# A third weight buffer for the experts of a hybrid backbone step, experts in threes, empty experts at positions 3 and 4

## The chip, the core and the metric

The kernel runs on one core of a Trainium2 chip. That core has TensorE (matrix products), VectorE, ScalarE, GpSimd (called POOL in the rows) and SyncE (SP in the rows, which here only issues DMA transfers), an on-chip memory of 128 partitions, accumulators (PSUM, `ps` in the rows) and 16 DMA engines to and from the chip's main memory. The engines run side by side and wait for each other through semaphores. The metric is the device time of one execution in microseconds (us), the median of several runs.

## What is computed

One inference step of a model with two layers. Context tokens (128) and latent tokens (256) make three tiles of 128 tokens. Each layer has attention (differential attention in the first, neighbourhood attention in the second) and then a mixture of experts. All is in 32-bit floats. Cut to the mixture:

```python
def hier_moe(h, w_rg, b_rg, w_re, b_re, w_gate, w_up, w_down):
    xt = h.reshape(B * T, D)                                  # D = 1024
    g_sel = jnp.argmax(xt @ w_rg + b_rg, -1)                  # 1 of 4 groups
    e_logits = (xt @ w_re + b_re).reshape(n, 4, 8)
    top_v, top_i = lax.top_k(e_in_group, 2)                   # 2 of its 8 experts
    gates = jax.nn.softmax(top_v, -1) * p_g
    ...
    def one_block(args):                                      # tokens of one expert
        hb = jax.nn.silu(xb @ w_gate[e]) * (xb @ w_up[e])     # 1024 -> 512
        return (hb @ w_down[e]) * w[:, None]                  # 512 -> 1024
```

Every token goes to two of 32 experts, so 768 pairs of a token and an expert are worked through in each layer. An expert that got no token does nothing.

## The kernel before

The program is written engine by engine, with the order of each engine's instructions by hand. Attention streams its weights through six slots of 1 MB (`raw`, slots 0 to 5 of `ring`). The mixture that follows is the part the change touches.

**Blocks.** The tokens of an expert are cut into blocks of 32 (`BLK`). A block is four steps: GpSimd gathers its 32 token rows from main memory into `xg` (L530) and VectorE turns them into `xs` (L1480); TensorE multiplies by gate and up (`gate_up`, L1032, in two halves); ScalarE takes the Silu (L720), VectorE the product (L1485), TensorE turns it (L1039) and multiplies by down (L1050); VectorE copies the result to `yo` (L1493) and GpSimd scatters it to main memory (L540). There is one `xg`, one `xs` and one `yo`. A gather is issued when the tile before has been turned, and a result is copied when the store before has landed. The number of blocks per expert is only known at run time, so TensorE runs a loop over blocks inside a loop over experts.

**Routing.** VectorE and small products on TensorE choose the experts and write a table `tabi` on chip: the list of used experts (`T_LIST`; the two experts of token 0 come first, the others by number), the running sum of blocks (`T_CUM`), the counts. Every engine reads numbers from that table into its registers (`table`, L291).

On these inputs the router uses 22 experts with 37 blocks in layer 0, in the order of the list 3, 4, 2, 1, 1, 2, 4, 2, 2, 2, 1, 1, 2, 1, 1, 1, 2, 1, 1, 1, 1, 1 blocks, and 19 experts with 36 blocks in layer 1: 2, 2, 1, 1, 1, 1, 1, 1, 3, 1, 6, 2, 1, 4, 1, 1, 1, 5, 1. Loads and positions are counted from 0 here.

**Weights.** An expert has six chunks of 1 MB: four of gate and up, two of down. `ring` has 12 slots, two buffers of six: one is `raw`, the other lies over tiles of attention that are free by then (`qkv`, `hT`). SyncE issues the chunks of one expert after the other (`load`, L376). Loads 0 and 1 go out before the routing has ended, since the experts of token 0 are known first. Each later chunk waits until TensorE has read the same slot of the expert two positions earlier (`taken`), and until the chunk before it in the same slot place has landed, so that up to six are under way.

**Pairs.** [...] If the number of used experts is odd, one empty expert is added at the end: a dummy of one block, which reads old weights and whose result goes to spare rows. SyncE raises the landing semaphores by hand for it.

## Time and profile before

| | us |
|---|---|
| median of 3 runs | 1508.82 (1507.54 to 1511.47) |
| the profiled execution | 1507.88 |
| its span, first to last instruction | 1505.7 |
| TensorE busy with matmuls | 1110.1 (74%) |
| VectorE / ScalarE / GpSimd busy | 380.5 / 183.8 / 223.6 |
| mixture of layer 0, first gate and up to last block | about 385 to 748 |
| mixture of layer 1 | about 1123 to 1466 |

Times of rows count from the start of the span. A busy share over the whole span says little here, since the mixture's limit changes between transfers and TensorE with the number of blocks of an expert; the rows of stretches and the dated rows of issues and Silus are what to read.

### The profile page before, as it was taken

The numbers are of one execution on the slowest core, as the hardware profiler recorded it, in microseconds if no ns is written. First come the engines' busy times: TensorE is split into PE (matmuls) and PEld (weight loads), VectorE is DVE, ScalarE is ACT, GpSimd is POOL, SyncE is SP. The second block draws the span as 40 slices with busy tenths as digits, with TensorE's granted clock in tenths as the row PEclk, the third lists the DMA queues.
The fourth block names the chain that finished last, engine by engine and source line by source line (L and its number), as shares of the span: only waits on it lengthen the run. The fifth ranks groups of instructions, "written<-read, shape, count | busy, mean of one in ns | idle before, by whom it ended". The sixth has DMA issues, their size and how long they took to land.

```text
span 1505.7 us, 26053 instructions
## 1 busy us (share of the span) xinstructions
PE 1110.1 (74%) x9618; PEld 586.0 (39%) x9619; DVE 380.5 (25%) x905; ACT 183.8 (12%) x488; POOL 223.6 (15%) x424
## 2 busy tenths in 40 slices
PE   3899988796686776765529998999637557877660
PEld 1333344443343443332214444775424223444330
DVE  0021037586111111000061112325841001111017
ACT  0110036100000000000030003441000000000000
POOL 0000003100232232211101000000003112323130
PEclk9999999895898998778659999898759679999795
DMA  8876880139479999999875422001288999699923
GB/s 318 289 264 245 344 347 1 56 140 364 187 297 418 378 416 416 416 416 417 323 273 154 126 98 98 1 1 69 93 335 346 417 416 415 232 417 371 417 70 124
DMA packets 83424, 396.12 MB, mean 263 GB/s; under 512 B 14900, under 2 KB 15060, under 8 KB 55224
## 3 DMA queue, kind: packets, MB, share of 16 engines
q1 hardware_dynamic: 62624, 349.77, 58.2%
q0 software_dynamic: 13728, 43.13, 8.5%
q10 hardware_dynamic: 7032, 2.71, 0.7%
q8 instruction: 23, 0.38, 0.1%
q14 instruction: 17, 0.14, 0.0%
HBM read 378.97 MB, written 16.72 MB: 263 GB/s over the span
## 4 chain that ended last, share of the span: by engine, by line
PE 42%; DMA 34%; issue 10%; DVE 9%; ACT 3%; DVEq 1%; POOLq 1%; SPq 0%; POOL 0%; ACTq 0%
DMA ring<-in_w_up_dram 22%; PE ps L785 14%; PE ps L1032 9%; PE ps L942 6%; PE ps L1050 4%; DMA ring<-in_w_down_dram 4%; DMA xg<-xmod,idx 2%; PE ps L912 2%; DMA ring<-in_w_gate_dram 2%; DMA x<-in_x_sample_dram 1%; PE ps L761 1%; PE ps L879 1%; PE ps L886 1%; POOLq L439 1%; PE ps L897 1%
## 5 line engine op out<-in xcount | busy, mean ns | idle before, releaser
L1032 PE MATMUL ps<-ring,xs 128*32 128x256 f32 x4736 | 319.4, 425 | 135.7 <-DMA ring<-in_w_up_dram 92.9
L1032 PEld LDWEIGHTS ps<-ring,xs 128*32 128x32 f32 x4736 | 178.3, 120 | 268.8 <-issue 192.4
L785 PE MATMUL ps<-ring,hT 128*128 128x512 f32 x576 | 255.0, 602 | 5.8 <-ACT hT L615 4.2
L1050 PE MATMUL ps<-ring,hm 128*32 128x256 f32 x2368 | 162.1, 418 | 32.6 <-ACT hm L723 27.1
L785 PEld LDWEIGHTS ps<-ring,hT 128*128 128x128 f32 x576 | 110.0, 193 | 149.6 <-issue 141.5
L1050 PEld LDWEIGHTS ps<-ring,hm 128*32 128x32 f32 x2368 | 73.4, 117 | 96.4 <-ACT hm L723 42.2
L1485 DVE TENSOR_TENSOR hp<-sg,ps 128x128 f32<-128x128 f32 x74 | 21.3, 288 | 343.9 <-ACT sg L720 343.9
L720 ACT ACTIVATE sg<-ps 128x128 f32<-128x128 f32 x74 | 20.5, 278 | 618.1 <-PE ps L1032 618.1
L1493 DVE COPY yo<-ps 128x256 f32<-128x256 f32 x74 | 31.4, 425 | 245.4 <-DMA ybuf<-yo,idy 147.7
L942 PE MATMUL ps<-ring,qT 128*128 128x512 f32 x192 | 85.1, 604 | 3.0 <-DVE qT L1304 1.8
L530 POOL DMA_INDIRECT xg<-xmod,idx x78 | 77.4, 992 | 62.4 <-POOL idx L527 62.4
L540 POOL DMA_INDIRECT ybuf<-yo,idy x74 | 73.9, 998 | 60.8 <-POOL idy L537 60.0
L527 POOL COPY idx<-toki 128x1 int32 (+1 forms) x78 | 14.3, 184 | 350.8 <-DVE xs L1480 287.1
L1039 PE MATMUL ps<-cst,hp 128*128 128x128 f32 x74 | 25.6, 347 | 54.2 <-DVE hp L1485 52.8
L942 PEld LDWEIGHTS ps<-ring,qT 128*128 128x128 f32 x192 | 36.8, 194 | 48.7 <-issue 45.1
L671 ACT ACTIVATE hT<-ps,negm 128x384 f32<-128x384 f32 (+1 forms) x96 | 48.0, 506 | 62.1 <-DVE negm L1230 33.1
L761 PE MATMUL ps<-ring,cond 128*32 128x512 f32 x384 | 51.3, 666 | 2.0 <-DMA ring<-in_w_ada_dram 2.0
L1039 PEld LDWEIGHTS ps<-cst,hp 128*128 128x128 f32 x74 | 10.7, 144 | 95.3 <-DVE hp L1485 95.3
L1230 DVE TENSOR_REDUCE negm<-ps 128x2 f32<-128x768 f32 (+1 forms) x48 | 37.2, 778 | 38.5 <-PE ps L886 26.7
L653 ACT ACTIVATE qkv<-ps 128x1024 f32<-128x1024 f32 x18 | 18.4, 1024 | 232.6 <-PE ps L785 232.6
L912 PE MATMUL ps<-qkv,hT 128*128 128x64 f32 (+1 forms) x240 | 45.8, 319 | 0.0
L879 PE MATMUL ps<-kT,qT 64*128 64x384 f32 (+1 forms) x192 | 42.3, 527 | 4.0 <-ACT hT L671 2.3
(253 smaller groups left out, 839.7 us busy)
## 6 DMA issues: line engine op xcount, KB each, us to landing
ring<-in_w_gate_dram SPq DMA_DIRECT2D x82, 1024.0 KB, 15.5
ring<-in_w_up_dram SPq DMA_DIRECT2D x82, 1024.0 KB, 15.6
ring<-in_w_down_dram SPq DMA_DIRECT2D x82, 1024.0 KB, 15.6
ring<-in_w_ada_dram SPq DMA_DIRECT2D x48, 1024.0 KB, 7.9
ring<-in_w_qkv_a_dram SPq DMA_DIRECT2D x12, 1024.0 KB, 5.3
ring<-in_w_qkv_b_dram SPq DMA_DIRECT2D x12, 1024.0 KB, 13.4
modb<-mdram POOLq DMA_DIRECT2D x12, 512.0 KB, 7.8
qkv<-ybuf SPq DMA_DIRECT2D x6, 1024.0 KB, 8.4
```

The costliest lines, as they stand in the source:

```text
L530: pool.indirect_dma_start(out=xg[:, :], out_offset=None, in_=xmod.rearrange("r (j w) -> (r j) w", j=G), in_offset=bass.IndirectOffsetOnAxi ...
L540: pool.indirect_dma_start(out=ybuf.rearrange("r (j w) -> (r j) w", j=G), out_offset=bass.IndirectOffsetOnAxis(ap=idy[:, 0:1], axis=0), in_ ...
L671: ins = act.activation(e[:, h, 0:n], ps[:, 2 * (u % 2) + h, 0:n], ACT.Exp, bias=negm[:, u % 2, h:h + 1], accum_out=sums[:, t % 2, h, u % P ...
L761: ins = mm(ps[j * BLK:(j + 1) * BLK, ADA_BANK[i], :], cond[:, k, :], raw[:, n % RING, j * 512:(j + 1) * 512], start=False, stop=(k == KD - 1))
L785: ins = mm(ps[:, 2 * t + hf, :], lhs[:, k, t * P:(t + 1) * P], raw[:, slot, kk * D + hf * 512:kk * D + (hf + 1) * 512], start=(k == 0), st ...
L879: ins = mm(ps[:, 2 * (u % 2) + h, 0:keys[t]], qT[HD * h:HD * (h + 1), j, t * P:(t + 1) * P], kT[HD * h:HD * (h + 1), j, key0[t]:key0[t] + ...
L912: ins = mm(tile_ps(3)[:, lo:lo + w], probT[u % 2][:, h, i * P:(i + 1) * P], values(t, i, lo, lo + w), start=(i == 0), stop=(i == nk - 1))
L942: ins = mm(ps[:, 2 * t + hf, :], oT[:, k, t * P:(t + 1) * P], raw[:, n % RING, kk * D + hf * 512:kk * D + (hf + 1) * 512], start=(k == 0), ...
L1032: ins = mm(ps[j * BLK:(j + 1) * BLK, 1, 0:W].rearrange("p (a n) -> p a n", a=2), xs[:, k, :], w[:, :, at:at + FW], start=(k == 0), stop=(k ...
L1039: nc.tensor.transpose(ps[:, 3, 0:P], hp[:, :], ident).then_inc(ht_done[l], 1)
L1050: ins = mm(ps[j * BLK:(j + 1) * BLK, 5, 0:WD], hm[:, 2 * c + q, :], ring[:, slot + GU + c, q * D + j * WD:q * D + (j + 1) * WD], start=(c ...
L1230: v.tensor_reduce(negm[:, u % 2, :], sc[:, :, 0:n], AX, ALU.max, negate=True).then_inc(negm_rdy[l], 1)
```

## The change

`ring` gets a third buffer of six slots. It lies over `qT`, `kT`, `kctx`, `vctx` and `o`, which attention leaves idle, and over `rt`, the workspace of the routing. TensorE's loop body holds three experts, with the buffers in the order second, first, third (`BASE`). The number of positions is filled up to a multiple of three by empty experts, which stand at positions 3 and 4 and not at the end: with 22 and 19 experts there are two of them in each layer. They have one block each and wait for no load of their own.

Load 2 now goes out before the loop of loads, once the routing has left its workspace (`rt_free`) and the token rows are stored. Each later load waits until the expert three positions earlier has been read; a real expert from 3 on stands `shift` = 2 positions later than its number. Tables for the landing value (`T_LAND`) and the buffer (`T_BASE`) of a position are added, and the routing computes the number of triples, the number of dummies and the shifted sums. The core of the diff:

```diff
+BUFS = 3
-NB = (NT * P * TOPK + NE * (BLK - 1)) // BLK
+NB = (NT * P * TOPK + NE * (BLK - 1)) // BLK + BUFS + 1
-HALVES = 2
+BASE = (RING, 0, 2 * RING)
...
-        (ring,) = overlay([("ring", [P, 2 * RING, CH], F32)])
+        (ring,) = overlay([("ring", [P, BUFS * RING, CH], F32)])
...
                 for i in range(2):
-                    load(i, picks[i], None)
+                    load(i, picks[i], BASE[i], None)
 
                 sp.wait_ge(tab_rdy[l], 1)
-                n_load = table(sp, T_NLD, 3, NE)
+                n_load = table(sp, T_NLD, BUFS + 1, NE)
                 n_blk = table(sp, T_NBLK, 24, NB)
-                with sp.Fori(2, n_load) as i:
-                    load(i, table(sp, T_LIST + i, 0, NE - 1), table(sp, T_CUM + i, 0, NB))
+                shift = table(sp, T_SHIFT, 0, BUFS)
+                sp.wait_ge(xmod_w[l], 16 * NT)
+                sp.wait_ge(rt_free[l], 1)
+                load(2, table(sp, T_LIST + 2, 0, NE - 1), BASE[2], None)
+                with sp.Fori(BUFS, n_load) as i:
+                    at = i + shift
+                    load(i, table(sp, T_LIST + i, 0, NE - 1), table(sp, T_BASE + at, 0, 2 * RING),
+                         table(sp, T_CUM + at - 1, 0, NB))
...
-                for s in range(RING):
-                    sp.sem_inc(moe_land[l][s], 16)
...
+                mm(ps[:, 3, NE:2 * NE], rt[0:NE, 1700:1700 + P], rt[0:NE, 1440:1440 + NE], start=True, stop=True)
...
-                with pe.Fori(0, n_act // HALVES) as pair:
-                    for half in range(HALVES):
-                        at = pair * HALVES + half
-                        landed = at * 16 + 16
+                with pe.Fori(0, n_trip) as trip:
+                    for turn in range(BUFS):
+                        at = trip * BUFS + turn
+                        landed = table(pe, T_LAND + at, 16, 16 * NE)
                         first = table(pe, T_CUM + 1 + at, 0, NB)
                         end = table(pe, T_CUM + 2 + at, 1, NB)
                         with pe.Fori(first, end) as b:
-                            gate_up(b, (1 - half) * RING, landed)
+                            gate_up(b, BASE[turn], landed)
                             transpose_h(b)
-                            down(b, (1 - half) * RING, landed)
+                            down(b, BASE[turn], landed)
...
+                v.tensor_scalar(rt[0:NE, 1700:1700 + P], cst[0:NE, C_ONE:C_ONE + P], rt[0:NE, 608:609], None, ALU.mult)
...
+                chain(v.tensor_copy(count, ps[:, 4, 2:3]))
+                chain(v.tensor_copy(rt[0:NE, 605:606], ps[0:NE, 4, 1:2]))
+                chain(v.tensor_scalar(di, count, 2.0, 43.0, ALU.add, ALU.mult))
+                chain(v.tensor_single_scalar(di, di, 7, op=ALU.arith_shift_right))
+                chain(v.tensor_scalar(trips, di, 2.0, None, ALU.max))
+                chain(v.scalar_tensor_tensor(spare, trips, float(BUFS), count, ALU.mult, ALU.subtract))
+                chain(v.scalar_tensor_tensor(place, ordn, BUFS - 0.5, spare[0:NE], ALU.is_gt, ALU.mult))
+                chain(v.tensor_tensor(place, place, ordn, ALU.add))
...
+                chain(v.tensor_scalar(early, iota[0:1, 0:N_CUM], BUFS - 0.5, shift0, ALU.is_gt, ALU.mult))
+                chain(v.tensor_tensor(early, iota[0:1, 0:N_CUM], early, ALU.subtract))
+                chain(v.tensor_scalar(tabi[:, T_LAND:T_BASE], early, 1.0, 16.0, ALU.add, ALU.mult))
...
                 chain(v.tensor_tensor(gatew[:, 1, :], gatew[:, 0, :], rx[:, :, NG], ALU.mult))
+                dve.sem_inc(rt_free[l], 1)
```

Three places show what moves. First SyncE's queue in layer 0, between the loads that go ahead of the table and the loop of loads. `TENSOR_LOAD` is a read of the table into a register, `ISA` a bare wait or register instruction. Before:

```order
L376 DMA ring<-in_w_down_dram 128x2x1024
L291 TENSOR_LOAD tabi [waits tab_rdy_0]
L291 ISA x2
L291 TENSOR_LOAD tabi
L291 ISA x2
L387 UNCONDITIONAL_BRANCH
L387 ISA
L291 TENSOR_LOAD tabi
L291 ISA x3
L291 TENSOR_LOAD tabi
```

The same place in the changed kernel:

```order
L295 TENSOR_LOAD tabi [waits rt_free_0,xmod_w_0]
L295 ISA x2
L379 ISA [waits moe_land0_0,st_free]
L379 DMA ring<-in_w_gate_dram 128x2048
L379 DMA ring<-in_w_up_dram 128x2048 [waits moe_land0_1,st_free]
L379 ISA [waits moe_land0_2,st_free]
L379 DMA ring<-in_w_gate_dram 128x2048
L379 DMA ring<-in_w_up_dram 128x2048 [waits moe_land0_3,st_free]
L379 DMA ring<-in_w_down_dram 128x2x1024 [waits moe_land0_4,st_free]
L379 ISA [waits moe_land0_5,st_free]
L379 DMA ring<-in_w_down_dram 128x2x1024
L394 UNCONDITIONAL_BRANCH
```

The six chunks of load 2 stand ahead of the loop now, behind the end of the routing, and wait for no block.

Second, TensorE in layer 0 from the end of one expert's block to the first matmul of the next one in the same loop body. Before:

```order
L1061 COMPARE_AND_BRANCH
L291 TENSOR_LOAD tabi
L291 ISA x3
L291 TENSOR_LOAD tabi
L291 ISA x2
L1061 UNCONDITIONAL_BRANCH
L1061 ISA
L1026 ISA [waits xs_rdy_0]
L1032 MATMUL ps<-ring,xs 32x256 [waits moe_land0_1,moe_land0_0]
```

The same place in the changed kernel:

```order
L1068 COMPARE_AND_BRANCH
L295 ISA
L295 TENSOR_LOAD tabi
L295 ISA x2
L295 TENSOR_LOAD tabi
L295 ISA x3
L295 TENSOR_LOAD tabi
L295 ISA x2
L1068 UNCONDITIONAL_BRANCH
L1068 ISA
L1039 MATMUL ps<-ring,xs 32x256 [waits moe_land0_1,moe_land0_0,xs_rdy_0]
```

A third read, of the landing value, stands between two experts.

Third, VectorE in the routing of layer 0, between the counts of blocks (`rt_pe`) and the copy of the slots. Before:

```order
L1400 TENSOR_SCALAR kT<-cst,kT 32x128
L1406 COPY kT<-ps 32x2 [waits rt_pe_0]
L1407 TENSOR_SCALAR kT<-cst,kT 32x32
L1408 TENSOR_SCALAR kT<-cst,kT 32x34
L1413 COPY kT<-ps 128x96
```

The same place in the changed kernel:

```order
L1409 TENSOR_SCALAR kT<-cst,kT 32x128
L1417 COPY kT<-ps 128x1 [waits rt_pe_0]
L1418 COPY kT<-ps 32x1
L1419 TENSOR_SCALAR kT<-kT 128x1
L1420 TENSOR_SCALAR kT<-kT 128x1
L1421 TENSOR_SCALAR kT<-kT 128x1
L1422 SCALAR_TENSOR_TENSOR kT<-kT 128x1
L1423 SCALAR_TENSOR_TENSOR kT<-kT 32x1
L1424 TENSOR_TENSOR kT<-kT 32x1
L1425 TENSOR_SCALAR kT<-cst,kT 32x32
L1426 TENSOR_SCALAR kT<-cst,kT 32x38
L1431 COPY kT<-ps 128x96
```

One copy has become eight operations of one column in a chain.

## Rows read from the trace of the kernel before

**Rows 1.** The page, part 4: the chain that ended last, by line

```profile
DMA ring<-in_w_up_dram 22%; PE ps L785 14%; PE ps L1032 9%; PE ps L942 6%; PE ps L1050 4%; DMA ring<-in_w_down_dram 4%; DMA xg<-xmod,idx 2%; PE ps L912 2%; DMA ring<-in_w_gate_dram 2%; DMA x<-in_x_sample_dram 1%; PE ps L761 1%; PE ps L879 1%; PE ps L886 1%; POOLq L439 1%; PE ps L897 1%
```

**Rows 2.** Stretches: us, each engine's busy time, TensorE's clock, DMA share, GB/s

```profile
385.00:404.00 19.00, 16.46 (x254) 9.20 (x258) 2.26 (x7) 1.11 (x4) 5.91 (x10) 0.89 0.10 29
...
517.00:744.00 227.00, 150.90 (x1965) 75.68 (x1956) 22.62 (x62) 11.65 (x42) 48.28 (x82) 0.81 1.01 412
...
1122.00:1135.00 13.00, 10.70 (x161) 5.90 (x161) 1.51 (x4) 0.56 (x2) 3.53 (x6) 0.83 0.07 24
...
1297.00:1314.00 17.00, 14.83 (x262) 8.38 (x258) 2.57 (x7) 1.11 (x4) 6.61 (x11) 1.00 0.13 42
...
1434.00:1466.00 32.00, 22.34 (x372) 12.41 (x364) 4.72 (x13) 2.22 (x8) 10.96 (x19) 1.00 0.13 40
```

**Rows 3.** The page, parts 5 and 6: Silus and loads of w_gate

```profile
L720 ACT ACTIVATE sg<-ps 128x128 f32<-128x128 f32 x74 | 20.5, 278 | 618.1 <-PE ps L1032 618.1
...
ring<-in_w_gate_dram SPq DMA_DIRECT2D x82, 1024.0 KB, 15.5
```

**Rows 4.** Timeline of SyncE's issues: start us, duration, row (first chunk of a load)

```profile
446.64 0.35 SPq L376 DMA_DIRECT2D ring<-in_w_gate_dram  x1
...
516.91 0.35 SPq L376 DMA_DIRECT2D ring<-in_w_gate_dram  x1
...
636.78 0.35 SPq L376 DMA_DIRECT2D ring<-in_w_gate_dram  x1
...
652.50 0.36 SPq L376 DMA_DIRECT2D ring<-in_w_gate_dram  x1
...
716.08 0.36 SPq L376 DMA_DIRECT2D ring<-in_w_gate_dram  x1
```

**Rows 5.** Timeline of ScalarE: the Silu of one block each

```profile
432.92 0.28 ACT L720 ACTIVATE sg<-ps 128x128 f32<-128x128 f32 x1 [5.51 <-PE ps L1032]
...
441.13 0.28 ACT L720 ACTIVATE sg<-ps 128x128 f32<-128x128 f32 x1 [6.92 <-PE ps L1032]
...
447.93 0.28 ACT L720 ACTIVATE sg<-ps 128x128 f32<-128x128 f32 x1 [5.51 <-PE ps L1032]
...
742.55 0.28 ACT L720 ACTIVATE sg<-ps 128x128 f32<-128x128 f32 x1 [13.72 <-PE ps L1032]
...
1157.86 0.28 ACT L720 ACTIVATE sg<-ps 128x128 f32<-128x128 f32 x1 [6.86 <-PE ps L1032]
...
1278.79 0.28 ACT L720 ACTIVATE sg<-ps 128x128 f32<-128x128 f32 x1 [6.97 <-PE ps L1032]
...
1451.53 0.28 ACT L720 ACTIVATE sg<-ps 128x128 f32<-128x128 f32 x1 [6.85 <-PE ps L1032]
...
1459.14 0.28 ACT L720 ACTIVATE sg<-ps 128x128 f32<-128x128 f32 x1 [6.31 <-PE ps L1032]
```

**Rows 6.** Timeline of the routing of layer 1

```profile
1101.67 0.61 PE L1000 MATMUL ps<-kT 32*128 32x32 f32 x2
...
1109.48 0.14 DVE L1440 TENSOR_SCALAR kT<-kT 1x1 int32<-1x1 int32 x1
1109.69 0.14 DVE L1441 CAST kT<-kT 1x1 f32<-1x1 int32 x1
...
1111.99 0.22 DVE L1451 TENSOR_SCALAR kT<-ps 128x57 f32<-128x57 f32 x1 [1.25 <-PE ps L1014]
```

**Rows 7.** Timeline beside a full stream, then the gathers' landing times

```profile
505.80 0.45 DVE L1480 STREAM_TRANSPOSE xs<-xg 128x256 f32<-128x256 f32 x1 [1.38 <-DMA xg<-xmod,idx]
...
507.49 0.99 POOL L530 DMA_INDIRECT xg<-xmod,idx  x1 [0.80 <-POOL idx L527]
...
513.80 0.45 DVE L1480 STREAM_TRANSPOSE xs<-xg 128x256 f32<-128x256 f32 x1 [2.57 <-DMA xg<-xmod,idx]
...
DMA to landing us min/median/max: 2.8/5.8/6.6
```

**Rows 8.** The page, part 3: the busier queue of instructions

```profile
q8 instruction: 23, 0.38, 0.1%
```

More of the change, by code:

```diff
@@ L1018, in _ @@
                 pe.wait_ge(tok_rdy[l], 1)
[L1019 removed]
+                n_trip = table(pe, T_TRIP, 2, (NE + BUFS) // BUFS)
                 def gate_up(b, slot, landed):
@@ L1404, in _ @@
                 dve.wait_ge(rt_pe[l], 3)
-                first_b, ordn, used = rt[0:NE, 604:605], rt[0:NE, 605:606], rt[0:NE, 601:602]
-                chain(v.tensor_copy(rt[0:NE, 604:606], ps[0:NE, 4, 0:2]))
+                ordn, used, place, n_act = (rt[0:NE, a:a + 1] for a in (605, 601, 606, 607))
+                count, trips, shift, spare = (col(a, 1) for a in (2045, 2046, 2047, 2048))
+                di = col(2044, 1).bitcast(I32)
+                chain(v.tensor_copy(count, ps[:, 4, 2:3]))
[6 more added lines that the diff above has]
+                chain(v.tensor_tensor(place, place, ordn, ALU.add))
                 v.tensor_scalar(rt[0:NE, 800:832], iota[0:NE, 0:NE], ordn, used, ALU.is_equal, ALU.mult)
-                v.tensor_scalar(rt[0:NE, 2304:2304 + N_CUM], iota[0:NE, 0:N_CUM], ordn, 1.0, ALU.subtract, ALU.is_gt)
+                v.tensor_scalar(rt[0:NE, 2304:2304 + N_CUM], iota[0:NE, 0:N_CUM], place, 1.0, ALU.subtract, ALU.is_gt)
                 dve.drain()
@@ new lines, in _ @@
+                early = one_row(1600, N_CUM)
+                v.tensor_scalar(low, cnt0, float(BUFS), 1.0, ALU.min, ALU.add)
+                chain(v.tensor_scalar(shift0, cnt0, float(BUFS), None, ALU.max))
+                chain(v.scalar_tensor_tensor(shift0, one_row(2046, 1), float(BUFS), shift0, ALU.mult, ALU.subtract))
+                chain(v.tensor_scalar(one_row(1500, N_CUM), iota[0:1, 0:N_CUM], low, 0.0, ALU.subtract, ALU.max))
+                v.tensor_scalar(one_row(1500, N_CUM), one_row(1500, N_CUM), spare0, None, ALU.min)
```

52 lines of the change are left out of this document (26 added, 26 removed).

## The prediction

> **What bounds the kernel now.** I read the page's chain first: 22% of the span in it is waiting for expert weights that arrive [rows 1]. So I looked at the two mixture stages, in three views. The stretches [rows 2] say whether the transfers run: beside the blocks they stand nearly still from 385 to 404, run full from 517 to 744 (412 GB/s), and in layer 1 stand still at 1122 to 1135, 1297 to 1314 and from 1434 on. Each stage therefore alternates: with experts of one block the transfers are the limit, with experts of several blocks both buffers are held, the stream stops, and TensorE is the limit. SyncE's issue rows [rows 4] date each load; ScalarE's Silu rows [rows 5], one per block, date the compute. Counts close: 82 issues of w_gate are two per expert, 41 experts; 74 Silus are 37 + 36 real blocks and one dummy [rows 3].
>
> Two rates. **Stream:** where every expert has one block and nothing stops, one expert comes each 15.72 us (636.78 to 652.50, [rows 4]). In it move 6.29 MB of weights and one gather and one store of 131 KB, so at that rate 15.09 us are weights and 0.63 us each block's own traffic. **Compute:** 6.80 us from block to block inside an expert (441.13 to 447.93), 7.61 at a change of expert inside a loop body (1451.53 to 1459.14), 8.21 where the loop jumps back (432.92 to 441.13), all [rows 5]: 0.8 and 1.4 on top.
>
> A check of the stream rate on before: from the first issue of load 8 (516.91) to that of load 21 (716.08) are 199.2 us [rows 4]. Twelve loads, one chunk of 2.52 and 19 blocks' traffic make 181.1 + 2.5 + 12.0 = 195.6; the rest, 3.6, I keep as the time to start and land.
>
> **The change, part by part.**
>
> *Routing, both layers.* Seven more chained one-column VectorE operations before the tables' matmuls, one more for the slots, one more 32x128 row. Such operations follow each other every 0.21 to 0.23 us (1109.48, 1109.69, [rows 6]): 7 x 0.23 + 0.3 = 1.9. TensorE gets one more small matmul pair ahead of them, the like of L1000 (two in 0.61, [rows 6]): 0.5. Sum 2.4 us per layer, all on the way to the first gather. The five further operations for the table lie in VectorE's wait of 1.25 us for L1014 [rows 6], and cost nothing beyond some 0.1. One copy at the start of the program: 0.2.
>
> *Table read.* TensorE now reads three numbers per expert where it read two. The 0.8 us of a change of expert hold two reads, the branch and the setup; I take 0.25 for the third, bounds 0 and 0.4.
>
> *Third load before the blocks.* It now goes out when the routing ends, with transfers otherwise idle (0.10 busy, [rows 2]). It moves beside the first blocks and slows their gathers a little: 0.5 us. The program never waited for that expert, so this alone gives nothing at its place.
>
> *What gates the fourth load.* Both layers have two dummies (22 and 19 experts, filled to 24 and 21). Load 3 goes to position 5, buffer 2, and waits until position 2 has been read. Before, that very event released load 4 (446.64, [rows 4]), and load 3 had gone 15 us earlier. So buffers 0 and 1 stay with experts already used, and the stream starts one load behind. The dummies keep TensorE busy meanwhile, but the weights' stream is what counts where the rest is bound by it.
>
> *Layer 0.* Load 3 goes at 446.64 + 2.4 (routing) + 0.5 (two reads) + 0.5 (slower gathers) - 0.6 (the jump back after position 1 is now inside the body) = 449.4. From there I see nothing that stops the stream: experts of four blocks last 4 x 6.8 + 0.8 = 28 us, under two loads, and three buffers cover that. Load 21's first issue is then 449.4 + 3.6 + 17 x 15.09 + 2.5 + 28.5 blocks x 0.63 = 449.4 + 3.6 + 256.5 + 2.5 + 18.0 = 730.0, where it was 716.08. The last block stands 26.5 behind that issue now (742.55) and then. **Layer 0: +13.9**, of it 3.4 from routing, reads and gathers, the rest from the late fourth load and two dummies' traffic, less the stops that the third buffer removes.
>
> *Layer 1.* Block 4, the last of position 2, had its Silu at 1157.86 [rows 5]; the next load leaves 1.29 ahead of such a Silu (446.64 against 447.93). Load 3: 1157.86 - 1.29 + 2.4 + 0.5 + 0.5 - 0.6 = 1159.4. The expert with six blocks is load 10. Its fourth chunk is in at 1159.4 + 3.6 + 7 x 15.09 + 4 x 2.52 + 12 x 0.63 = 1286.3, its first Silu 1.9 later, 1288.2, against 1278.79 before: 9 us late. From there TensorE is the limit, as the third buffer lets the stream run ahead: 21 further blocks x 6.80 = 142.8; six changes in the body 4.8; two jumps back 2.8; eight third reads 2.0; a late fifth chunk 0.7; and gathers. A gather's cycle beside a full stream is 8.0 us (transpose at 505.80, next gather 507.49, next transpose 513.80, [rows 7]), longer than the 6.80 of a block, so runs of blocks lose their lead: I take 2.5, bounds 0 and 13. Together 155.6, last Silu at 1443.8. Before it was 1459.14, with the stops and the dummy of 7.6 at the end. **Layer 1: -15.3.**
>
> *Loading of instructions.* Before shows no cost of instruction loading in the loops: the busier of the two instruction queues carries 23 packets, 0.38 MB, over the whole program [rows 8], though the blocks' loop bodies run 74 times. I add nothing for it to the sum. The Trainium skill ("Runtime: NRT & Kernel Launch", Instruction fetch mechanics) says that a taken branch out of a two-page window waits for its page to be fetched, and it also gives TensorE's memory as 128 KiB, which would hold the longer body: by the first, rival C below is what happens, by the second the sum stays, and the one load of each part seen here fits the second better.
>
> **Sum:** 13.9 - 15.3 + 0.2 = -1.2. Against the profiled execution, 1507.88, that is 1506.7. The median of the runs is 0.9 higher, so **1507.6 us**, rounded to 1508. A measurement of this kernel can tell about 0.3% (4.5 us) from no change.
>
> **The rivals.**
>
> *A. Nothing stalls in layer 1.* The gathers keep up, the third read hides, routing costs 1.5. Layer 0 gets 0.9 + 0.5 cheaper, layer 1 by 0.9 + 0.5 + 2.5 + 2.0 + 0.7 = 6.6: 1508 - 8 = 1500. For it: with the stream at rest a gather lands in as little as 2.8 us [rows 7], and then the cycle is short. Against: the 8.0 us cycle beside a full stream, in the same group.
>
> *B. Gathers become the bound.* Slower. Place: layer 1 from load 10 on. The third buffer keeps the stream full beside long runs of blocks; if all 21 intervals take 8.0 they last 168 in place of 155.6: +12.4, 1520. With half of the intervals so, about +6, 1514. It decides from a mean interval above 7.5 us: then nothing of layer 1's gain is left over layer 0's loss. For it: the cycle is in the trace. Against: the stream will pause when three buffers are full.
>
> *C. The longer body is loaded anew.* Slower. Three experts stand in a body in place of two. If the jump back fetches, it costs what a small transfer costs to land, 2.8 to 5.8 us by the gathers [rows 7], at the two jumps back that lie where TensorE is the limit, before positions 15 and 18 of layer 1; the others lie in waits for weights. +6 to +12, 1514 to 1520. For it: the body grows by half. Against: the count of packets, which shows no second load of the shorter one. The Trainium skill's page above is the one that names such a wait.
>
> *D. The dummies are free in layer 0.* If the stream caught up all but what routing costs, 1508 - 10.5 = 1497.5. For it: the third buffer removes every later stop. Against: after 517 before had almost none to remove [rows 2].
>
> **How the numbers follow.** My forecast 0.46 (its own range 1503 to 1512, mostly inside 0.3%, some 0.06 below and 0.02 above); A 0.22 (0.18 beyond 0.3%); B 0.14 (0.12 beyond); C 0.07 (0.06 beyond); D 0.06; the rest, 0.05, spread. Faster by more than 0.3% 0.31, within 0.46, slower 0.23. Range 1498 to 1519: it leaves out D, the far ends of B and C, and most of the rest. Faster and slower together hold more than the middle; the sum is a difference of two terms of 14 and 15 us.
>
> **What would show it.** In the changed profile: load 3 of layer 0 at about 449, load 21 at 730, stream full from 451 on; last Silu of layer 0 near 756 and 13.9 late. In layer 1 the six-block expert's first Silu about 9 us later than before, counted from the stage's start, then 156 us to the last. Position 3's and 4's blocks with no wait for weights. More than 23 packets of instructions beyond the longer program's share would be C; intervals of 8 us in layer 1, B. If load 3 leaves much before position 2 is read, my reading of the gate is wrong.

## The result, and the profile after

The changed kernel took 1511.95 us (median of 20 runs, 1508.01 to 1514.09) beside 1506.01 (20 runs) of the kernel before: a ratio of 1.003, 95% interval 1.0019 to 1.0041 (the medians alone differ by 5.9 us, or 0.39%). Forecast were 1508 and a change of -1.2 us. It is slower by 0.3%, about 4.5 us: inside the range of 1498 to 1519, but clear of noise and the other way than the forecast's sum. The profiled execution took 1513.28, span 1511.4, where before it had 1505.7.

The page of the changed kernel (parts 3, 4, 5 and 6), to hold against [rows 1, 3, 8]:

```profile
q8 instruction: 24, 0.39, 0.1%
...
DMA ring<-in_w_up_dram 20%; PE ps L792 14%; DMA ring<-in_w_down_dram 10%; PE ps L1039 6%; PE ps L949 6%; PE ps L1057 3%; DMA ybuf<-yo,idy 3%; PE ps L919 2%; DMA x<-in_x_sample_dram 1%; DMA ring<-in_w_gate_dram 1%; PE ps L768 1%; PE ps L886 1%; PE ps L893 1%; POOLq L446 1%; PE ps L904 1%
...
L727 ACT ACTIVATE sg<-ps 128x128 f32<-128x128 f32 x77 | 21.4, 278 | 611.8 <-PE ps L1039 611.8
...
ring<-in_w_gate_dram SPq DMA_DIRECT2D x82, 1024.0 KB, 15.8
```

77 Silus, three more than before: two empty experts in each layer where there was one in all. 24 packets of instructions for 23 (the second such queue has 20 for 17). The wait for up weights is still the chain's largest item.

The issues of SyncE (first chunk of loads 0, 2, 3 and 21 of layer 0), which answer to [rows 4]:

```profile
353.51 0.38 SPq L379 DMA_DIRECT2D ring<-in_w_gate_dram  x1
...
383.76 0.36 SPq L379 DMA_DIRECT2D ring<-in_w_gate_dram  x1
...
453.35 0.36 SPq L379 DMA_DIRECT2D ring<-in_w_gate_dram  x1
...
735.00 0.36 SPq L379 DMA_DIRECT2D ring<-in_w_gate_dram  x1
```

and the Silus that answer to [rows 5]: the first of layer 0, those on both sides of a change in the body (411.04, 419.27) and of the first jump back (454.72, 463.50), the last of layer 0; the first of layer 1, the six-block expert's first, the last:

```profile
397.43 0.28 ACT L727 ACTIVATE sg<-ps 128x128 f32<-128x128 f32 x1 [16.21 <-PE ps L1039]
...
411.04 0.28 ACT L727 ACTIVATE sg<-ps 128x128 f32<-128x128 f32 x1 [5.51 <-PE ps L1039]
...
419.27 0.28 ACT L727 ACTIVATE sg<-ps 128x128 f32<-128x128 f32 x1 [6.94 <-PE ps L1039]
...
454.72 0.28 ACT L727 ACTIVATE sg<-ps 128x128 f32<-128x128 f32 x1 [5.51 <-PE ps L1039]
...
463.50 0.28 ACT L727 ACTIVATE sg<-ps 128x128 f32<-128x128 f32 x1 [7.49 <-PE ps L1039]
...
761.25 0.28 ACT L727 ACTIVATE sg<-ps 128x128 f32<-128x128 f32 x1 [13.47 <-PE ps L1039]
...
1149.28 0.28 ACT L727 ACTIVATE sg<-ps 128x128 f32<-128x128 f32 x1 [15.55 <-PE ps L1039]
...
1307.06 0.28 ACT L727 ACTIVATE sg<-ps 128x128 f32<-128x128 f32 x1 [8.83 <-PE ps L1039]
...
1464.49 0.28 ACT L727 ACTIVATE sg<-ps 128x128 f32<-128x128 f32 x1 [6.95 <-PE ps L1039]
```

Load 3 leaves at 453.35, 1.4 ahead of the Silu of position 2's last block (454.72): the gate is the one that the prediction read. From there to load 21 are 281.65 us (forecast 280.6).

Stretches (columns as in [rows 2]): TensorE works and the transfers nearly rest until position 2 is read, then the stream runs full to the end of layer 0; in layer 1 it runs beside nearly all that is left.

```profile
397.00:453.00 56.00, 44.83 (x760) 25.11 (x756) 8.67 (x24) 4.44 (x16) 17.84 (x31) 1.00 0.19 68
454.00:761.00 307.00, 205.88 (x2923) 108.13 (x2914) 33.20 (x90) 16.66 (x60) 70.62 (x121) 0.88 1.02 414
...
1307.00:1464.00 157.00, 121.48 (x2034) 68.54 (x2037) 23.51 (x63) 11.66 (x42) 49.42 (x84) 1.00 0.89 360
```

Cut at six dates, the two layers add up like this. The changed kernel was profiled a second time, as e5_after below, and has two columns.

| stretch, us | before | change forecast | change, first profile | change, e5_after |
|---|---|---|---|---|
| start to first expert load | 350.9 | +0.2 | +2.6 | -0.4 |
| layer 0, first load to first Silu | 40.0 | +2.4 | +3.9 | +3.2 |
| layer 0, first to last Silu | 351.6 | +11.5 | +12.2 | +12.4 |
| last Silu to layer 1's first load | 346.3 | 0 | -1.3 | -2.6 |
| layer 1, first load to first Silu | 39.7 | +2.4 | +3.4 | +3.3 |
| layer 1, first to last Silu | 330.6 | -17.7 | -15.4 | -12.5 |
| last Silu to the end | 46.6 | 0 | +0.3 | +0.7 |
| sum | | -1.2 | +5.7 | +4.0 |

So the blocks of layer 0 went as forecast, the way to the first block cost more in both layers, and layer 1 gave back less. The two profiles of the same kernel differ by up to 2.9 us in a stretch, and no smaller difference should be read from one of them.

### The profile page after: what moved, and what is told of

Its sections match the earlier page's. It is cut to its first block, busy times and chain, and to the rows that moved or that the text cites. A ratio compares the mean times of both kernels' runs of the same rounds, so it can differ in the third digit from the quotient of the medians.

```text
span 1511.4 us, 26978 instructions
## 1 busy us (share of the span) xinstructions
PE 1110.2 (73%) x9909; PEld 592.4 (39%) x9910; DVE 388.2 (26%) x943; ACT 185.5 (12%) x494; POOL 230.6 (15%) x436
## 4 chain that ended last, share of the span: by engine, by line
PE 38%; DMA 38%; issue 10%; DVE 9%; ACT 2%; DVEq 1%; POOLq 1%; POOL 0%; SPq 0%; ACTq 0%
DMA ring<-in_w_up_dram 20%; PE ps L792 14%; DMA ring<-in_w_down_dram 10%; PE ps L1039 6%; PE ps L949 6%; PE ps L1057 3%; DMA ybuf<-yo,idy 3%; PE ps L919 2%; DMA x<-in_x_sample_dram 1%; DMA ring<-in_w_gate_dram 1%; PE ps L768 1%; PE ps L886 1%; PE ps L893 1%; POOLq L446 1%; PE ps L904 1%
## 5 line engine op out<-in xcount | busy, mean ns | idle before, releaser
L1039 PE MATMUL ps<-ring,xs 128*32 128x256 f32 x4928 | 316.0, 411 | 137.8 <-DMA ring<-in_w_up_dram 74.4
L1039 PEld LDWEIGHTS ps<-ring,xs 128*32 128x32 f32 x4928 | 181.6, 117 | 264.3 <-issue 163.0
L1057 PE MATMUL ps<-ring,hm 128*32 128x256 f32 x2464 | 160.5, 403 | 30.5 <-ACT hm L730 28.4
L1507 DVE STREAM_TRANSPOSE xs<-xg 128x256 f32<-128x256 f32 x79 | 35.1, 444 | 55.4 <-DMA xg<-xmod,idx 55.4
L1046 PEld LDWEIGHTS ps<-cst,hp 128*128 128x128 f32 x77 | 10.9, 142 | 96.8 <-DVE hp L1512 96.8
L886 PE MATMUL ps<-kT,qT 64*128 64x384 f32 (+1 forms) x192 | 43.9, 545 | 4.0 <-ACT hT L678 2.3
```

The costliest lines, as they stand in the source:

```text
L886: ins = mm(ps[:, 2 * (u % 2) + h, 0:keys[t]], qT[HD * h:HD * (h + 1), j, t * P:(t + 1) * P], kT[HD * h:HD * (h + 1), j, key0[t]:key0[t] + ...
L1039: ins = mm(ps[j * BLK:(j + 1) * BLK, 1, 0:W].rearrange("p (a n) -> p a n", a=2), xs[:, k, :], w[:, :, at:at + FW], start=(k == 0), stop=(k ...
L1046: nc.tensor.transpose(ps[:, 3, 0:P], hp[:, :], ident).then_inc(ht_done[l], 1)
L1057: ins = mm(ps[j * BLK:(j + 1) * BLK, 5, 0:WD], hm[:, 2 * c + q, :], ring[:, slot + GU + c, q * D + j * WD:q * D + (j + 1) * WD], start=(c ...
L1507: v.transpose(xs[:, :, :].rearrange("p k n -> p (k n)"), xg[:, :]).then_inc(xs_rdy[l], 1)
```

## The experiments

My theory: the third buffer is worth a lot in both layers, and the empty experts at positions 3 and 4 take it away, since they hold two of three buffers while the stream should start; the smaller losses are the third table read, the longer routing, and load 2 beside the first gather. The rivals: the losses are mostly those smaller ones; the stream cannot run earlier anyway, because it would meet the gathers.

### Empty experts behind the last expert

```diff
-                chain(v.scalar_tensor_tensor(place, ordn, BUFS - 0.5, spare[0:NE], ALU.is_gt, ALU.mult))
+                chain(v.scalar_tensor_tensor(place, ordn, 1000.0, spare[0:NE], ALU.is_gt, ALU.mult))
...
-                v.tensor_scalar(low, cnt0, float(BUFS), 1.0, ALU.min, ALU.add)
+                v.tensor_scalar(low, cnt0, 1.0, None, ALU.add)
...
-                v.tensor_copy(tabi[:, T_SHIFT:T_PRE], shift0)
+                v.tensor_scalar(tabi[:, T_SHIFT:T_PRE], shift0, 0.0, None, ALU.mult)
```

> The changed kernel with the two empty positions of each layer moved from positions three and four to behind the last expert; their number, the three buffers and every wait stay. Theory (the empties in front lock two buffers while the stream of weights should already be running): in the changed kernel load 3 of layer 0 leaves at 453.35, when position 2 is done; here it needs only position 0, so it can leave some 30 us earlier, near 425, and the loads behind it with it. Against that stand two blocks of 6.80 and two changes of about 0.8, now behind the last expert, where they lie open: 15. Layer 0 from the first to the last Silu goes from 363.8 to about 353 (30 less 15, less what the waits for the front blocks take), layer 1 from 315.2 to about 310, the whole 15 us under the changed kernel, near 1497, a ratio to the kernel before near 0.993. Rival 1 (the loss is the longer routing and the third load beside the first gathers, and where the empties stand matters little): within 4 us of the changed kernel, 1508 to 1516, and load 3 earlier but the last load no earlier. Rival 2 (a load that leaves earlier collides with the gathers of the first blocks and stalls them): first blocks spaced over 7.5 us instead of 6.80, gain under 5 us.

Measured: ratio 0.9908 (0.9882 to 0.9934), 1494.18 us. SyncE's issues of loads 3 and 21 of layer 0, and the last Silu of it:

```profile
408.18 0.36 SPq L379 DMA_DIRECT2D ring<-in_w_gate_dram  x1
...
704.40 0.36 SPq L379 DMA_DIRECT2D ring<-in_w_gate_dram  x1
...
748.31 0.28 ACT L727 ACTIVATE sg<-ps 128x128 f32<-128x128 f32 x1 [6.94 <-PE ps L1039]
```

Load 3 left at 408.18 and no longer at 449.64 (e5_after), 41 us earlier where 30 were expected; load 21 at 704.40 in place of 731.22. Blocks were 352.4 us in layer 0 (364.0) and 310.2 in layer 1 (318.1). The gain over the changed kernel is 1.2%, 18 us where 15 were expected, with the same number of empty experts, and the kernel is 0.9% faster than before. Counted from the first load, load 21 leaves 28.3 us earlier than in e5_after; the two empty blocks, which now lie open at the end, take 17.0 of that back, and layer 0's blocks are 11.6 us shorter. Rival 1 falls: the place alone is worth 18 us. The first blocks kept their 6.80 us, so rival 2 falls too.

### No third table read

```diff
-                        landed = table(pe, T_LAND + at, 16, 16 * NE)
+                        landed = at * 16 + 16
...
+                load(3, table(sp, T_LIST + 3, 0, NE - 1), BASE[2], table(sp, T_CUM + 4, 0, NB), 0, 32)
-                with sp.Fori(BUFS, n_load) as i:
+                with sp.Fori(BUFS + 1, n_load) as i:
```

SyncE adds 32 by hand to the landing semaphores with load 3 (the last argument), for the two empty positions, and the later loads and waits count from there.

> The changed kernel without the third table read that TensorE does ahead of each expert: the value to wait for is worked out from the position by arithmetic, and SyncE adds to the landing semaphores once, with load 3, what the two empty positions would have brought. Empties, routing and buffers stay. Theory (the third read lies open where TensorE is the limit; a change of expert inside the body takes 8.2 to 8.3 us from Silu to Silu, against 7.6 in the kernel before, so 0.6 a read): a change back at 7.6; layer 0, which waits for weights in most positions, loses 1 to 2 us, layer 1, where TensorE is the limit, 7 to 9; the whole 8 to 10 us under the changed kernel, near 1502.5, a ratio to the kernel before near 0.997. Rival 1 (the prediction's own price of 0.25, the rest of the 0.6 comes with the body being longer): a change at 8.0, the whole 3 us less. Rival 2 (the read is hidden, since the positions wait for their weights anyway): no difference, 1510 to 1514.

Measured: ratio 1.0009 (0.9995 to 1.0023), 1508.39 us: 0.2% under the changed kernel, 3 us and not 8 to 10. What TensorE waited for, over layer 1's blocks (us in total, times, longest), in the changed kernel:

```profile
PE ps L1039 <- issue: 17.9, 12, 1.8
```

and without the read:

```profile
PE ps L1042 <- issue: 9.4, 13, 1.3
```

The read is real: a change in the body fell from 8.23 to 7.60, and the time that TensorE spends on nothing but its own issue from 17.9 to 9.4 us in layer 1 and from 14.5 to 5.8 in layer 0. But it paid little. Layer 0's blocks took 363.7 (364.0), as there the weights are late anyway. In layer 1 they took 314.3, against 315.2 and 318.1 in the two profiles of the changed kernel: the six-block expert came 2.8 to 4.0 us sooner after the first Silu, and from it to the last Silu were 159.3 us, not fewer than the 157.4 and 159.0 with the read. The changes themselves were shorter there too: the eight of them cost 8.4 us beyond 6.80 in place of 13.7 and 14.7. But the blocks inside the experts lost 8.1 us, where they had lost 1.0 and 1.6. TensorE's rows, two waits for the second chunk of down weights and one for VectorE; VectorE's row, the copy of a result that waited for the store before it and held that product back; and a stretch with the granted clock (the number behind POOL's busy time):

```profile
1304.03 1.93 PE L1060 MATMUL ps<-ring,hm 128*32 128x256 f32 x16 [1.44 <-DMA ring<-in_w_down_dram]
...
1426.48 0.85 PE L1060 MATMUL ps<-ring,hm 128*32 128x256 f32 x12 [0.94 <-DMA ring<-in_w_down_dram]
...
1384.32 0.33 PE L1049 MATMUL ps<-cst,hp 128*128 128x128 f32 x1 [1.46 <-DVE hp L1515]
...
1383.60 0.42 DVE L1523 COPY yo<-ps 128x256 f32<-128x256 f32 x1 [4.75 <-DMA ybuf<-yo,idy]
...
1384.00:1388.00 4.00, 3.31 (x39) 1.70 (x43) 0.71 (x3) 0.28 (x1) 2.06 (x4) 0.74 1.01 398
```

The wait for VectorE is 0.71 in other blocks. The granted clock fell to 0.50 (the level of 1.2 GHz) for 3 to 4 us behind the first of these waits and again from 1386, and TensorE's matmuls took some 3.4 us more for it; e5_after has one such fall, from 1368 on, which cost about 1.7 us, and the first profile of the changed kernel has none behind the six-block expert. So in this profile waits for transfers and a lower clock took what the changes saved; whether the shorter changes bring the lower clock about, one profile each does not show. For the whole the runs decide: 3 us. That is the size that rival 1 named, but its mechanism, a change at 8.0, is not there; the theory had the change right, 7.6, and the gain wrong. In layer 0 rival 2, the hidden read, holds.

### Load 2 behind the first half block

```diff
                 sp.wait_ge(rt_free[l], 1)
+                sp.wait_ge(gu_used[l], 3)
                 load(2, table(sp, T_LIST + 2, 0, NE - 1), BASE[2], None)
```

> The changed kernel with one wait more on SyncE: load 2 leaves only when TensorE has used the first half of the weights of block 0 (it left at 383.76 in layer 0, 13.6 us ahead of the first Silu). Theory (load 2 runs beside the routing's last transfers and the first gather, which then take longer; the stretch from the first load to the first Silu grew by 3.9 us in layer 0 and 3.4 in layer 1, of which 2 is the routing): that stretch shrinks by 1 to 2 us in each layer, the expert of load 2 is not needed before position 2, and the first loads behind it leave later by at most what position 2 now waits; the whole 2 to 4 us under the changed kernel. Rival 1 (the growth is the routing's and the cold clock's, not the transfer's): first Silu no earlier, and the whole 0 to 5 us slower, since load 2 lands later and position 2 waits for it. Both can hold in one layer each.

Measured: ratio 0.9985 (0.997 to 1.0), 1506.49 us, 0.45% under the changed kernel, 5 to 7 us where 2 to 4 were expected. The first gather of layer 0 and the turning of its rows (the end of the gather). Before:

```profile
379.19 1.05 POOL L530 DMA_INDIRECT xg<-xmod,idx  x1 [0.86 <-POOL idx L527]
...
384.67 0.45 DVE L1480 STREAM_TRANSPOSE xs<-xg 128x256 f32<-128x256 f32 x1 [6.47 <-DMA xg<-xmod,idx]
```

In the changed kernel:

```profile
383.86 1.05 POOL L537 DMA_INDIRECT xg<-xmod,idx  x1 [0.86 <-POOL idx L534]
...
390.54 0.45 DVE L1507 STREAM_TRANSPOSE xs<-xg 128x256 f32<-128x256 f32 x1 [7.66 <-DMA xg<-xmod,idx]
```

With load 2 held back:

```profile
381.44 1.05 POOL L538 DMA_INDIRECT xg<-xmod,idx  x1 [0.86 <-POOL idx L535]
...
385.32 0.45 DVE L1508 STREAM_TRANSPOSE xs<-xg 128x256 f32<-128x256 f32 x1 [4.86 <-DMA xg<-xmod,idx]
```

5.48, 6.68 and 3.88 us. What the transfers did beside these three gathers, with a fourth from e7_routing below (the last two numbers: share of the DMA engines, GB/s), before, changed, load 2 held back, e7_routing:

```profile
379.19:384.67 5.48, 0.00 (x0) 0.00 (x0) 0.00 (x0) 0.00 (x0) 1.05 (x1) 0.50 0.76 301
...
383.86:390.54 6.68, 0.00 (x0) 0.00 (x0) 0.00 (x0) 0.00 (x0) 1.04 (x1) 0.50 1.03 404
...
381.44:385.32 3.88, 0.00 (x0) 0.00 (x0) 0.00 (x0) 0.00 (x0) 1.05 (x1) 0.50 0.53 198
...
382.23:385.76 3.53, 0.00 (x0) 0.00 (x0) 0.00 (x0) 0.00 (x0) 1.05 (x1) 0.50 0.59 223
```

From first load to first Silu layer 0 took 40.2 (43.2 and 43.9 in the changed kernel), layer 1 42.3 (43.0 and 43.1). Blocks: 364.0 in layer 0, 316.4 in layer 1, as in the changed kernel's two profiles. So the gather beside load 2 costs 3 us in layer 0. In layer 1 it is 1.2 to 1.7 us longer (6.15 and 6.64 for 4.99), but only 0.6 to 0.7 reach the first Silu, since TensorE's first 64 matmuls took 6.32 us at a clock of 0.57 here, and 5.78 and 5.41 at 0.62 and 0.66 in the changed kernel. Rival 1 falls, and holding the load back costs nothing there: load 3 waits for position 2 in any case.

### No empty experts at all

```diff
-                        landed = table(pe, T_LAND + at, 16, 16 * NE)
+                        landed = at * 16 + 16
...
-                        with pe.Fori(first, end) as b:
-                            ...
+                        if turn:
+                            with pe.If(first < end):
+                                work()
+                        else:
+                            work()
```

`work` is the loop over blocks as it was. The routing's operations for places and shifts go as well.

> Three buffers and triples without empty positions: a position behind the last expert is skipped by a branch on TensorE, so none has to be made up; with them go the table of landing values and its read, and the routing operations that work out the places. Load 2 leaves as early as in the changed kernel. The sum of the first two experiments with the two blocks a layer saved as well. Theory (the third buffer is worth its gain in both layers, and the empties give it back): layer 0 has 22 experts and 37 blocks, layer 1 19 and 36. Layer 0 stays bound by the stream: 22 loads, the last one needs its 15.72 after the one before, so first load to last Silu is about 22 x 15.72 plus the last expert's blocks; against the changed kernel load 3 leaves 28 to 30 us earlier, layer 0 is 28 less and layer 1 22 less, with the reads 5 less again: 50 to 58 us under the changed kernel, near 1457, a ratio to the kernel before near 0.967. Rival 1 (the stream cannot run earlier, because the loads then meet the gathers and the blocks of the first experts): half of it, 1480 to 1490. Rival 2 (the branch costs what the empties did: TensorE loads the code behind it anew, over 1 us per position): layer 1 gives back 19 us, near 1476.

Measured: ratio 0.9659 (0.9635 to 0.9683), 1456.37 us. It beats both kernels, and both rivals fall: the time is under 1476, and a change of expert takes 7.72 to 7.77 us with the branch, not over 1 us more than the 7.60 without it. Loads 3 and 21 and the last Silu of layer 0:

```profile
405.03 0.36 SPq L379 DMA_DIRECT2D ring<-in_w_gate_dram  x1
...
700.42 0.36 SPq L379 DMA_DIRECT2D ring<-in_w_gate_dram  x1
...
727.57 0.28 ACT L726 ACTIVATE sg<-ps 128x128 f32<-128x128 f32 x1 [15.26 <-PE ps L1037]
```

Blocks: 334.8 us in layer 0 (before 351.6, changed 364.0), 295.6 in layer 1 (330.6, and 315.2 to 318.1). What TensorE waited for in layer 0's blocks:

```profile
PE ps L1037 <- DMA ring<-in_w_up_dram: 40.1, 16, 4.7
...
PE ps L1037 <- DVE xs L1499: 11.9, 15, 1.1
```

A new wait stands beside those for weights: 11.9 us in 15 places for the gathered rows, where the kernel before had 0.6 in one. All lie in one run of blocks, from 461 to 594 us, where the blocks follow each other every 7.4 to 8.1 us, also inside the expert of four blocks (7.41, 7.47 and 8.00 where 6.80 would do): the gather's cycle beside a full stream, near the 8.0 of [rows 7].

### The changed kernel again, on the same chip as the next three

> The changed kernel itself, beside the kernels of this call, so that they can be held against it on one chip. Both theories: the ratio to the kernel before between 1.001 and 1.005, about 1512 where the kernel before takes 1507. The first load of layer 0 left at 353.51 in its first profile, against 350.91 to 351.98 in the profiles of the kernel before and of the first four experiments; if that was the profiled execution's own, it leaves here between 351 and 352.5.

Measured: 1.0031 (1.0019 to 1.0042), 1511.41 us. The first load left at 350.53, a little before the expected 351, so the 2.6 us at the start of the first profile were that execution's own.

### No empty experts, and load 2 held back

The last two edits together.

> The kernel without empty positions and with SyncE's added wait ahead of load 2 (it leaves when half of block 0's weights are used): the two gains together. Theory (both are apart: load 2 takes from the gather and the first block, the empties from the stream): from the first load to the first Silu 39 to 40 us in both layers against 41.1 and 40.3 without the wait, the blocks' stretch within 1 us of 334.8 and 295.6; the whole 1 to 4 us under the kernel without the wait, near 1453, a ratio to the kernel before near 0.964. Rival (with no empties position 2 comes too soon after load 2): position 2 waits for its weights in layer 1, where it begins 22 us after the first Silu (1135.89 against 1113.78), and the whole is the same or up to 5 us slower, 1456 to 1461.

Measured: ratio 0.9717 (0.9692 to 0.9741), 1464.64 us: the rival, and worse than it said, 8 us slower than without the wait. TensorE at the second block of position 1 in layer 0, which waits for its rows:

```profile
419.26 3.66 PE L1038 MATMUL ps<-ring,xs 128*32 128x256 f32 x64 [1.96 <-DVE xs L1500]
```

That block came 8.95 us after the one before, not 6.81. Its gather took 8.05 us (410.52 to 418.57) for 6.65: load 2, which left at 391.70, was still under way when load 3 left at 404.92, and the transfers were full from 400 to 404.9 (share 0.99), where they had nearly rested (0.05) with load 2 already in. In layer 1 position 2 came 8.78 us after the block before it, not 7.74, but not for want of load 2: TensorE waited 1.77 us for its gathered rows. So the rival had the sign and not the wait. There load 2 left 39.2 us after load 0 where it had been 28.4, load 5 79.5 (71.4), load 18 295.8 (288.4): the stream stayed over 7 us late to the end. And the first gather gained little: 5.64 and 5.74 us (6.26 and 6.28 without the wait), because with the shorter routing it starts while load 1 still runs. The same edit gained 0.45% where load 3 waits for something else, and cost 0.6% where the stream could have run.

### The longer routing alone, on the kernel before

```diff
+                mm(ps[:, 3, NE:2 * NE], rt[0:NE, 1700:1700 + P], rt[0:NE, 1440:1440 + NE], start=True, stop=True)
...
+                v.tensor_scalar(rt[0:NE, 1700:1700 + P], cst[0:NE, C_ONE:C_ONE + P], rt[0:NE, 608:609], None, ALU.mult)
...
+                chain(v.tensor_copy(count, ps[:, 4, 2:3]))
+                chain(v.tensor_scalar(dj, count, 2.0, 43.0, ALU.add, ALU.mult))
...
+                chain(v.tensor_tensor(place, place, ordn, ALU.add))
```

> The kernel before with the routing operations added that the change adds ahead of the first gather (one matrix product into a bank that the routing uses already, eleven VectorE operations), their results unused. Theory (they lie in a chain that nothing else shortens, 2.1 us of the 3.9 by which the stretch from the first load to the first Silu grew in layer 0, as much in layer 1): that stretch is 42 and 41.7 us against 40.0 and 39.7, all behind it moves along, the whole 3 to 5 us slower, a ratio of 1.002 to 1.0035. Rival (the stream of weights takes it up, since loads 0 and 1 have their weights long before): no difference, a ratio of 1.000.

Measured: ratio 1.0022 (1.0004 to 1.004), 1510.48 us. In layer 0 the gather started 30.3 us after the first load, 28.3 before, and ended in 3.53 us:

```profile
382.23 1.05 POOL L530 DMA_INDIRECT xg<-xmod,idx  x1 [0.86 <-POOL idx L527]
...
385.76 0.45 DVE L1493 STREAM_TRANSPOSE xs<-xg 128x256 f32<-128x256 f32 x1 [4.51 <-DMA xg<-xmod,idx]
```

So the 2.0 us of routing were won back on the gather, and the first Silu stood 39.9 after the first load (40.0 before), not at the expected 42. In layer 1 the routing took 2.2 us more and the gather 4.77 for 5.80, and yet the first Silu came 2.3 later: the first 64 matmuls took 1.1 us more. Here, and in the kernel before:

```profile
1125.02 6.38 PE L1033 MATMUL ps<-ring,xs 128*32 128x256 f32 x64 [9.87 <-DVE xs L1493]
...
1123.22 5.24 PE L1032 MATMUL ps<-ring,xs 128*32 128x256 f32 x64 [11.26 <-DVE xs L1480]
```

The granted clock from the turning of the rows to the Silu was 0.56 here and 0.67 there; with a clock of 1.00 the same 64 take 3.66. The whole is 3 us, the low end of the theory, with an interval that nearly reaches the rival's.

### No empty experts, with a third table read

```diff
+                        table(pe, T_CUM + at, 0, NB)
                         landed = at * 16 + 16
```

> The kernel without empty positions, with one table read more on TensorE ahead of each expert again, its value unused. Taking the read from the changed kernel made a change of expert 0.6 us shorter and yet the blocks' stretch no shorter in layer 0 and 0.9 us shorter in layer 1: the weights were late by what the change no longer took. Theory (the read is covered wherever the stream of weights sets the pace within a position or two): a change takes 8.3 us where neither waits, against 7.75, the whole 1 to 3 us slower than without it, 1457 to 1460. Rival (without the empties TensorE is the limit in more positions, and each read lies open): 0.6 x 40 experts less the dozen that wait long, 12 to 17 us slower, 1468 to 1473. Rival 2 (the 0.6 was not the read's, but that of the arithmetic's being cheaper elsewhere): changes at 7.75 still.

Measured: ratio 0.9678 (0.9654 to 0.9701), 1457.26 us; without the read 0.9659 (0.9635 to 0.9683). The intervals overlap, and the difference of 3 us is in the theory's 1 to 3; 12 to 17 are excluded. Silus on both sides of a change in the body:

```profile
443.37 0.28 ACT L726 ACTIVATE sg<-ps 128x128 f32<-128x128 f32 x1 [7.13 <-PE ps L1037]
...
450.17 0.28 ACT L726 ACTIVATE sg<-ps 128x128 f32<-128x128 f32 x1 [5.51 <-PE ps L1037]
```
 
```profile
467.47 0.28 ACT L726 ACTIVATE sg<-ps 128x128 f32<-128x128 f32 x1 [7.10 <-PE ps L1037]
...
475.84 0.28 ACT L726 ACTIVATE sg<-ps 128x128 f32<-128x128 f32 x1 [7.07 <-PE ps L1037]
```

The first two belong to one expert (6.80), the second two to two experts (8.37, with 7.72 in the kernel without the read). Rival 2 falls with that. Blocks took 334.1 us in layer 0 and 296.7 in layer 1, against 334.8 and 295.6. What hid the read in layer 0 is not the stream alone: TensorE's waits for gathered rows fell from 11.9 us to 0.8 there, as its own issue went from 1.8 to 15.0. The gathers needed that time anyway.

This is also the cleanest comparison for the parts of the change. Against before, with nothing empty in layer 0 in either and one read more: the third buffer takes 17.5 us off layer 0's blocks and 33.9 off layer 1's (of which one empty block at the end, 7.6). Against the changed kernel, with the same three reads: the empty experts in front cost 30 us in layer 0 and 18 to 21 in layer 1. The stream's dates agree: counted from the first load, layer 0's last load leaves at 349.5 here and at 380.7 in e5_after, layer 1's at 288.1 and 313.4, 31 and 25 us apart. That is where the third buffer's gain went: for the most part not to the gathers, not to the read, but into two buffers that stood locked behind empty positions while the stream waited.

## Why the prediction was wrong, point by point

- **The gate of load 3: right.** It left 1.4 us ahead of position 2's last Silu, and e1_last moved it by 41 us, and shortened layer 0's blocks by 11.6.
- **Layer 0's stream: right.** 281.65 us from load 3 to load 21, forecast 280.6; blocks +12.2 and +12.4, forecast +11.5.
- **Routing: right in size, not in effect.** The first gather starts 2.1 us later after the first load in layer 0 and 2.5 in layer 1, forecast 2.4. But in layer 0 the first Silu does not move for it (39.9 for 40.0 in e7_routing), since the gather then meets less of loads 0 and 1.
- **The third load beside the first blocks: the step that failed.** "It moves beside the first blocks and slows their gathers a little: 0.5 us." Measured: the first gather takes 2.8 to 2.9 us more with load 2 beside it in layer 0 (6.68 and 6.79 for 3.88) and 1.2 to 1.7 in layer 1, and the way from the first load to the first Silu grew by 3.2 to 3.9 us in each layer, where 2.4 for the routing and 0.5 for this were forecast. (The 3.9 holds 0.8 of a first half block at a lower clock, 6.31 us for 5.52.) The sum had 1.0 us for both layers; holding the load back, in e3_late, takes 5 to 7 us off the whole, and the ratio is 0.9985 (0.997 to 1.0): the side of no change on which the forecast's sum of -1.2 lay. The profiles place some 4 of these us between first load and first Silu (3.0 to 3.7 in layer 0, 0.6 to 0.7 in layer 1); the rest has no place in them. The reason that the prediction gave, "with transfers otherwise idle (0.10 busy, [rows 2])", reads a stretch that begins at 385, when the first gather is over. During that gather, 379.19 to 384.67, the share was 0.76. That gather had run against loads 0 and 1, so a longer routing should have made it cheaper (3.53 us in e7_routing), and load 2 took just that away.
- **The third table read: mis-sized.** Forecast 0.25, bounds 0 to 0.4. A change in the body went from 7.6 to 8.2, one read 0.6. In layer 1 the eight changes behind the six-block expert cost 13.7 and 14.7 us beyond 6.80 in the two profiles, 8.4 without the read; forecast, with reads and late chunk, 10.3. But e2_noread shows that little of this is got back by removing the read: 3 us in all, as much as the sum had for it (0.5 + 0.5 + 2.0). That the total fits is luck: each read costs over twice the price, and most of them are hidden.
- **Layer 1: gave back less.** "Together 155.6", from the six-block expert to the last Silu; it took 157.4 and 159.0, with reads at 0.6 as the largest part (2.8), and in e5_after a fall of the granted clock to 0.50 for some 3 us at one change (10.83 us for 8.83 in the first profile). "9 us late": counted from the stage's first load it came 10.9 and 12.0 late. Forecast -17.7 for its blocks, measured -15.4 and -12.5. Of the 5.2 us between forecast and e5_after's span, layer 1's blocks have 5.2, the two ways to the first Silu 1.7, layer 0's blocks 0.9; against it the stretch between the layers came out 2.6 shorter. In the first profile layer 1's blocks have only 2.3 of 6.9. So one profile each does not settle how much of the miss is layer 1's; the runs of e3_late, twelve beside twelve, do show the load's part.
- **The stretch between the layers: a term put at nothing.** It came out 1.3 and 2.6 us shorter. TensorE was busy 291.4 and 290.2 us in it for 293.4, at a granted clock of 0.89 for 0.87, which is as much as the stretch lost or more. The prediction had no term for it, and it hid part of the miss.
- **Gathers, rival B: nearly absent, and 2.5 us too much in the sum.** Behind the six-block expert TensorE waited 1.1 us for gathered rows in e5_after and not at all in the first profile; one block of 7.70 there waited for weights. The mean interval is 7.50 and 7.57 us, at the 7.5 that the prediction named as B's sign, but the changes of expert make it, not the gathers, and 15.4 and 12.5 us of layer 1's gain were left. Gathers did become a bound in e4_no_empty, in layer 0, which the prediction did not consider.
- **Rival C: absent.** The jump back costs 8.8 against 8.2 before, and a change in the body 8.2 against 7.6: both grew by the same read, and without it, in e2_noread, the jump back of the longer body (three experts, two before) costs 8.1. The profile has 24 packets of instructions for 23. The prediction set two statements of the Trainium skill ("Runtime: NRT & Kernel Launch", Instruction fetch mechanics) beside each other; a wait at a jump out of a two-page window is in no row here.
- **Rival D: the wrong question.** I asked whether the empties were free in layer 0. From the first load layer 0 ends 15.6 to 16.1 us later than before, 13.9 forecast and 3.4 by the rival, so D is out. But the empties cost 30 us there against none at all, which the balance of gains and losses hid: I priced each layer against before (+13.9, -15.3) and never the third buffer without them.

The sum was a small difference of two large terms, and an error of 0.3% of the whole is a third of either term; that the time fell inside the range says little for the layers' terms. What was too confident was the forecast's own range, 1503 to 1512, whose upper end is where the time fell.

## What to carry to other kernels

Ask of a new buffer not what it gains against before, but what stands in it at the moment when the stream could start: filler work at the front of a ring locks buffers just when they are wanted. Price the change once without its side condition (here, that positions come in threes); if that number is many times the forecast, remove the condition: a branch over the empty positions in place of filling them was worth 3.5% here (e8_no_empty_read against e5_after, a shorter routing with it). And test a wait in the kernel that it is meant for, since holding back load 2 gained in one and lost in the other.

## What the runs showed of the hardware

- The first gather of 32 rows in layer 0 takes, from issue to the turning of its rows, 3.5 to 3.9 us where it meets only the last part of loads 0 and 1 (DMA share 0.59 and 0.53 over it), 5.5 where it meets more of them (0.76), and 6.7 beside a full stream with load 2 (1.03; 6.2 to 6.8 in the kernels that send load 2 early).
- One read of the on-chip table into a TensorE register costs 0.6 us on the path between two experts (8.23 against 7.60, 8.37 against 7.72), three times what a VectorE operation of one column takes [rows 6].
- A branch on two registers over a position, taken only over the two empty ones in each layer's last triple, leaves a mark of 0.1 to 0.2 us where it is not taken: most changes took 7.72 to 7.77 us with it and 7.58 to 7.62 without (two reads), 8.37 to 8.43 and 8.21 to 8.28 (three reads). In the kernel with two reads part of it can hide behind the gathers.
- The 64 matmuls of a block's gate and up take 3.66 us at a granted clock of 1.00; a stage's first ones took 5.24 us where the clock from the turning of the rows to the Silu was 0.67, 5.78 at 0.62, 6.38 at 0.56. The same kernel's two profiles differ by 0.9 us there in layer 0 (6.31 and 5.49).
- Left open: the stretch from layer 0's last Silu to layer 1's first load is 343.2 to 345.0 us in the five profiles of kernels with two empty experts a layer, and 345.9 to 346.6 in the five without or with one. TensorE is busy 289.5 to 291.4 us in the first at a granted clock of 0.89 to 0.90, and 293.4 to 293.5 in the others at 0.87 to 0.88; why the clock is higher there, nothing here shows.
